# Splitting weight panels into two parts: from two engines to VectorE alone

## The chip, the cores and the metric

One Trainium2 chip, 8 cores. Every core runs the same program on its own 64 prompt tokens and its own sample sequence of 4 tokens. The metric is the device time in microseconds of the slowest core; the kernel before takes 391.09 us (median of 3 runs, 389.41 to 391.76).

## The reference

One layer of a decoder: an mLSTM branch and a convolution branch, merged by gates, then a gated feed-forward network with a width-3 convolution. Reduced to its matrix products:

```python
z = rmsnorm(x) @ w_in                        # q, k, v, o, gates, glu, g_a, g_b
yA = (headnorm(mlstm(q, k, v)) * sigmoid(o)) @ w_mlstm_out
yB = silu(layernorm(causal_dwconv(glu))) @ w_conv_out
x  = x + (sigmoid(g_a) * yA + sigmoid(g_b) * yB) @ w_out
a, gt = split(causal_dwconv(rmsnorm(x) @ w_up))
x  = x + (silu(a) * gt) @ w_down             # then a final rmsnorm
```

Everything is float32.

## The kernel before

All weights stream from HBM in panels of 1 MB, 128 partitions by 2048 float32 columns (`PANEL`). SyncE issues their loads in one fixed order into a ring of 8 places (`ring`; the load is L477). A load waits until TensorE is done with the panel 8 places before.

There are two ways to use a panel. For glu, q and up, TensorE takes float32 weights straight from the ring (L518). The 28 panels v, o, ga, gb, co, mo, out (the list `SPLIT`, numbered m = 0 to 27 in this order, four of each) and the 11 panels of down are split instead into a high and a low part, each of type float32r:

- ScalarE copies the panel to a "hi" place, rounding it (`round_mix`, L952; `round_down`, L959). There are four or five places; a place is free again when TensorE has used the panel in it.
- The remainder, panel minus hi, is written to `ring_rest` by one subtraction. It is divided by columns: VectorE makes the first 1536 (`rest_mix` and `rest_down`, which call `rest`, L1355), GpSimd the last 512 (L1617).
- TensorE waits for all three semaphores of a panel and then runs three products for each block: hi by hi, rest by hi, hi by low (`token_rows`, L548 to L550, 24 matmuls a panel; for down L895 to L897).

The order on each engine is written out by hand. In VectorE's queue the `rest_mix` calls stand between the layernorm of the convolution branch, the head norm (L1442 to L1456), the state update (L1465), the products with the gates (L1487, `add_branches` at L1500 and L1503) and the remainders of activations. In the up stage VectorE runs the width-3 convolution for each of 11 jobs; the last four also do `rest_down` 0 to 3. `rest_down` 4 to 10 follow. GpSimd does only the long convolution, then its quarter of each of the 39 panels in order, with one small copy (L1624) between the mix panels and the down panels. On TensorE the last two down panels (9 and 10) are run as one group, by column pieces, so that the final additions start early.

Of the kernel before, what the change touches and what calls it, by code (L numbers as in the profile page):

```python
# [56 lines left out]
PANEL = KB * 2 * P  # L57
HALF = D // 2

REST_V = PANEL * 3 // 4  # L60
BANKS = 8
POOL_CONV = 5

# [74 lines left out]
def build_program():  # L138
# [234 lines left out]
    with ExitStack() as ctx:  # L373
        bank = [ctx.enter_context(nc.psum_tensor(f"bank{i}", [P, 512], F32)) for i in range(BANKS)]

        def sem(name):
# [16 lines left out]
                 "z_ready", "zs_ready", "ucs_ready", "mix_ready", "x1sq_ready", "x1sum_ready", "root2_ready", "dg2_ready",  # L393
                 "ub_state_set", "fconv_ready", "fsig_ready", "act_ready", "x2_ready", "x2sq_ready", "x2sum_ready",
                 "root3_ready", "rs3_ready", "yg_ready", "y_ready",
                 "mixw_hi_ready", "mixw_lo_ready", "mixw_lo_pool", "downw_hi_ready", "downw_lo_ready", "downw_lo_pool", "down_used", "first_used",
                 "hno_hi_ready", "hno_lo_ready", "uc_hi_ready", "uc_lo_ready", "hA_hi_ready",
                 "mix_hi_ready", "act_hi_ready", "act_lo_ready",
                 "cvo_ready")
# [53 lines left out]
        def part(buf, panel, cols):  # L453

            return buf[:, PANEL_AT[panel] % RING, cols]

        V_COLS, POOL_COLS = slice(0, REST_V), slice(REST_V, PANEL)

        block = ctx.enter_context(nc.Block())

# [39 lines left out]
        def _(pe):  # L500
# [34 lines left out]
            def token_rows(job, panel, hi, lo, ks=range(KB), last=True):  # L535

                m = SPLIT_AT[panel]
                pe.wait_ge(S["mixw_hi_ready"], m + 1)  # L540
                pe.wait_ge(S["mixw_lo_ready"], m + 1)
                pe.wait_ge(S["mixw_lo_pool"], m + 1)
                whi_m = place(m)[0][:, :].rearrange("p (k c) -> p k c", k=KB)
                wlo_m = part(ring_rest, panel, slice(0, PANEL)).rearrange("p (k c) -> p k c", k=KB)
                col = 2 * P * (panel[1] % 2)
                out = of(job)[0:hi.shape[2], col:col + 2 * P]
                for k in ks:
                    mm(out, hi[:, k, :], whi_m[:, k, :], start=k == 0 and col == 0, stop=False)  # L548
                    mm(out, hi[:, k, :], wlo_m[:, k, :], start=False, stop=False)  # L549
                    t = mm(out, lo[:, k, :], whi_m[:, k, :], start=False, stop=k == KB - 1 and col > 0 and last)  # L550
                return t
# [320 lines left out]
            for i in range(KF // 2):  # L872
                if i == 0:
                    for h in range(len(PIECES)):
                        claim(pe, ("down", h))
                pe.wait_ge(S["downw_hi_ready"], i + 1)
                pe.wait_ge(S["downw_lo_ready"], i + 1)
                pe.wait_ge(S["downw_lo_pool"], i + 1)
                pe.wait_ge(S["act_hi_ready"], i + 1)
                pe.wait_ge(S["act_lo_ready"], i + 1)  # L880
                whi_d = down_places[i % DOWN_HI][:, :].rearrange("p (k c) -> p k c", k=2)
                wlo_d = part(ring_rest, ("down", i), slice(0, PANEL)).rearrange("p (k c) -> p k c", k=2)
                weights = [(whi_d, wlo_d)]
                if i == KF // 2 - 2:

                    before = (whi_d, wlo_d)
                    continue
                if i == KF // 2 - 1:
                    weights = [before, (whi_d, wlo_d)]
                for h, cols in enumerate(PIECES):  # L890
                    out = of(("down", h))[0:W, 0:cols.stop - cols.start]
                    for n, (hi, lo) in enumerate(weights):
                        for k in range(2):
                            b = 2 * (i + 1 - len(weights) + n) + k
                            mm(out, act_hi[:, b, :], hi[:, k, cols], start=b == 0, stop=False)  # L895
                            mm(out, act_hi[:, b, :], lo[:, k, cols], start=False, stop=False)  # L896
                            t = mm(out, act_lo[:, b, :], hi[:, k, cols], start=False, stop=b == KF - 1)  # L897
                    if i == KF // 2 - 1:
                        filled(t, ("down", h))
                if i < KF // 2 - 1:  # L900
                    t.then_inc(S["down_used"], 1)
# [278 lines left out]
        def _(v):  # L1180
# [175 lines left out]

            def rest_mix(m):
                v.wait_ge(S["mixw_hi_ready"], m + 1)
                rest(part(ring_rest, SPLIT[m], V_COLS), part(ring, SPLIT[m], V_COLS), place(m)[0][:, V_COLS]).then_inc(S["mixw_lo_ready"], 1)

            def rest_down(i):
                p = ("down", i)
                v.wait_ge(S["downw_hi_ready"], i + 1)
                rest(part(ring_rest, p, V_COLS), part(ring, p, V_COLS), down_places[i % DOWN_HI][:, V_COLS]).then_inc(S["downw_lo_ready"], 1)

            v.wait_ge(S["hno_hi_ready"], 1)
            rest(hno_lo[:, :, :], hno[:, :, V0:GT], hno_hi[:, :, :]).then_inc(S["hno_lo_ready"], 1)
# [218 lines left out]
        @block.gpsimd  # L1586
        def _(g):
            tt = nc.gpsimd.tensor_tensor
            n_chain = [0]

            def link(ins):

                n_chain[0] += 1
                ins.then_inc(pool_chain, 1)
                g.wait_ge(pool_chain, n_chain[0])

            g.wait_ge(pk1_in, 16)
            nc.gpsimd.tensor_copy(upad[:, :, DEC_U:DEC_U + CK - 1], vec1("conv_state").rearrange("p (k t) -> p k t", k=KB)).then_inc(S["conv_state_set"], 1)

            g.wait_ge(S["u_ready"], 4)  # L1600
            g.wait_ge(S["conv_state_set"], 1)
            nc.gpsimd.tensor_copy(cvo[:, 0, :, :], upad[:, :, GP - (CK - 1):GP])
            nc.gpsimd.tensor_copy(cvo[:, 1, :, :], upad[:, :, UPW - (CK - 1):UPW]).then_inc(S["cvo_ready"], 1)

            n = POOL_CONV

            def tap(j):
                return conv_w[:, 0:n, j:j + 1].broadcast_to([P, n, WP])
            link(tt(uc[:, 0:n, 0:WP], upad[:, 0:n, 0:WP], tap(0), ALU.mult))
            for j in range(1, CK):  # L1610
                link(tt(ctmp[:, :, :], upad[:, 0:n, j:j + WP], tap(j), ALU.mult))  # L1611
                link(tt(uc[:, 0:n, 0:WP], uc[:, 0:n, 0:WP], ctmp[:, :, :], ALU.add))  # L1612
            tt(uc[:, 0:n, 0:WP], uc[:, 0:n, 0:WP], vec1("conv_b")[:, 0:n].unsqueeze(2).broadcast_to([P, n, WP]), ALU.add).then_inc(S["uc_pool"], 1)

            def rest(panel, place):
                return tt(part(ring_rest, panel, POOL_COLS), part(ring, panel, POOL_COLS), place[:, POOL_COLS].bitcast(F32), ALU.subtract)  # L1617

            for m, panel in enumerate(SPLIT):
                g.wait_ge(S["mixw_hi_ready"], m + 1)  # L1620
                rest(panel, place(m)[0]).then_inc(S["mixw_lo_pool"], 1)

            full(g, ("out", 1))
            nc.gpsimd.tensor_copy(ub[:, :, :, WP:WP + FK - 1], vec1("ffn_state").rearrange("p (i c t) -> p i c t", i=KF, c=2)).then_inc(S["ub_state_set"], 1)  # L1624
            for i in range(KF // 2):
                g.wait_ge(S["downw_hi_ready"], i + 1)
                rest(("down", i), down_places[i % DOWN_HI]).then_inc(S["downw_lo_pool"], 1)

    return nc

# [152 lines left out]
```

## Time and profile before

| | us |
|---|---|
| median of 3 runs | 391.09 |
| profiled execution, span of the slowest core (7) | 394.0 |
| fastest core of that execution (4) | 388.9 |
| TensorE busy | 373.2 (95%) |
| VectorE busy | 234.1 (59%) |
| ScalarE busy | 157.7 (40%) |
| GpSimd busy | 160.9 (41%) |

The profile page shows one execution on its slowest core. Busy time of TensorE is that of pipelined matmuls; time in which TensorE stands still appears as idle time ahead of an instruction, with the instruction that ended it. The stages on core 7: front, keys and q until 135 us, scores and heads until 168, mix panels (v to out) 168 to 272, up 272 to 352, down 352 to 387, final norm until 394.

### The profile page before, as it was taken

The numbers are of one execution on the slowest core, as the hardware profiler recorded it, in microseconds if no ns is written. First come the engines' busy times: TensorE is split into PE (matmuls) and PEld (weight loads), VectorE is DVE, ScalarE is ACT, GpSimd is POOL, SyncE is SP. The second block draws the span as 40 slices with busy tenths as digits, with TensorE's granted clock in tenths as the row PEclk, the third lists the DMA queues.
The fourth block names the chain that finished last, engine by engine and source line by source line (L and its number), as shares of the span: only waits on it lengthen the run. The fifth ranks groups of instructions, "written<-read, shape, count | busy, mean of one in ns | idle before, by whom it ended". The sixth has DMA issues, their size and how long they took to land.

```text
span 394.0 us, 7691 instructions; the slowest of 8 cores (388.9 to 394.0 us)
## 1 busy us (share of the span) xinstructions
PE 373.2 (95%) x2850; PEld 354.5 (90%) x2850; DVE 234.1 (59%) x422; ACT 157.7 (40%) x228; POOL 160.9 (41%) x109
## 2 busy tenths in 40 slices
PE   2999999999999999999999999999999999999992
PEld 2899899899999997789989999989999999998762
DVE  1112878726433167487678779952456556897953
ACT  2011726632152205196974777522210102335714
POOL 0000088888885001065462969970000000223960
PEclk9999988769798999998889989889999999998887
DMA  6999999920225810036989999995999999889301
GB/s 135 351 327 337 336 324 325 320 111 15 93 108 215 264 59 0 2 106 215 294 264 259 283 345 337 336 318 172 289 337 342 333 356 291 270 303 318 116 2 30
DMA packets 14385, 90.96 MB, mean 231 GB/s; under 512 B 1776, under 2 KB 3184, under 8 KB 4108
## 3 DMA queue, kind: packets, MB, share of 16 engines
q1 hardware_dynamic: 13508, 88.21, 68.4%
q10 hardware_dynamic: 840, 2.25, 2.0%
q8 instruction: 24, 0.39, 0.4%
q14 instruction: 13, 0.11, 0.1%
HBM read 88.65 MB, written 1.81 MB: 230 GB/s over the span
## 4 chain that ended last, share of the span: by engine, by line
PE 66%; DMA 11%; ACT 6%; DVE 6%; issue 4%; POOL 4%; POOLq 1%; SPq 1%; ACTq 0%; DVEq 0%
PE bank L518 25%; DMA xn_sb<-xn 8%; PE bank L548 6%; PE bank L550 5%; PE bank L549 5%; PE bank L741 4%; POOL ring_rest L1617 4%; PE bank L591 3%; PE bank L593 3%; PE bank L592 3%; DMA ring<-w_glu 2%; PE bank L702 2%; ACT hi L952 2%; PE bank L861 2%; DVE ring_rest L1355 1%
## 5 line engine op out<-in xcount | busy, mean ns | idle before, releaser
L1617 POOL TENSOR_TENSOR ring_rest<-ring,hi 128x512 fp32r<-128x512 f32 x37 | 92.2, 2511 | 127.0 <-ACT hi L959 83.6
L1355 DVE TENSOR_TENSOR ring_rest<-ring,hi 128x1536 fp32r<-128x1536 f32 x37 | 80.1, 2185 | 9.4 <-ACT hi L952 7.2
L518 PE MATMUL bank<-uc,ring 128*128 128x96 f32 x640 | 72.2, 276 | 0.0
L518 PEld LDWEIGHTS bank<-uc,ring 128*128 128x128 f32 x640 | 72.1, 193 | 0.0
L952 ACT ACTIVATE hi<-ring 128x2048 fp32r<-128x2048 f32 x26 | 48.8, 1914 | 5.7 <-PE bank L550 5.7
L591 PE MATMUL bank<-xhi,whi 128*128 128x258 f32 x144 | 44.8, 311 | 0.0
L593 PE MATMUL bank<-xhi,wlo 128*128 128x258 f32 x144 | 43.9, 305 | 0.0
L592 PE MATMUL bank<-xlo,whi 128*128 128x258 f32 x144 | 43.9, 305 | 0.0
L1612 POOL TENSOR_TENSOR uc<-uc,ctmp 128x330 f32<-128x330 f32 x30 | 33.0, 1100 | 4.3
L518 PE MATMUL bank<-xog,ring 128*128 128x100 f32 x256 | 32.6, 295 | 1.5 <-DMA ring<-w_glu 1.5
L518 PEld LDWEIGHTS bank<-xog,ring 128*128 128x128 f32 x256 | 32.3, 211 | 1.9 <-issue 1.9
L591 PEld LDWEIGHTS bank<-xhi,whi 128*128 128x128 f32 x144 | 31.1, 216 | 0.2
L592 PEld LDWEIGHTS bank<-xlo,whi 128*128 128x128 f32 x144 | 31.2, 217 | 0.0
L593 PEld LDWEIGHTS bank<-xhi,wlo 128*128 128x128 f32 x144 | 31.1, 216 | 0.0
L1611 POOL TENSOR_TENSOR ctmp<-upad,pk_sb 128x330 f32<-128x330 f32 x30 | 29.1, 968 | 4.6 <-POOL uc L1612 0.5
L548 PE MATMUL bank<-hi,hno_hi 128*70 128x256 f32 (+1 forms) x96 | 28.6, 298 | 1.4 <-DVE ring_rest L1355 1.4
L550 PE MATMUL bank<-hi,hno_lo 128*70 128x256 f32 (+1 forms) x96 | 28.0, 292 | 0.0
L549 PE MATMUL bank<-ring_rest,hno_hi 128*70 128x256 f32 (+1 forms) x96 | 28.0, 292 | 0.0
L959 ACT ACTIVATE hi<-ring 128x2048 fp32r<-128x2048 f32 x11 | 20.8, 1908 | 10.4 <-DMA ring<-w_down 7.0
L1230 DVE TENSOR_TENSOR wlo<-ring,whi 128x1024 fp32r<-128x1024 f32 x9 | 12.6, 1410 | 20.4 <-ACT whi L939 20.3
L895 PE MATMUL bank<-hi,act_hi 128*70 128x256 f32 (+1 forms) x66 | 22.4, 339 | 0.8 <-POOL ring_rest L1617 0.8
L896 PE MATMUL bank<-ring_rest,act_hi 128*70 128x256 f32 (+1 forms) x66 | 22.4, 339 | 0.0
(299 smaller groups left out, 702.4 us busy)
## 6 DMA issues: line engine op xcount, KB each, us to landing
ring<-w_up SPq DMA_DIRECT2D x22, 1024.0 KB, 10.2
ring<-w_down SPq DMA_DIRECT2D x11, 1024.0 KB, 7.7
ring<-w_glu SPq DMA_DIRECT2D x7, 1024.0 KB, 18.8
ring<-w_k SPq DMA_DIRECT2D x4, 1024.0 KB, 29.0
ring<-w_q SPq DMA_DIRECT2D x4, 1024.0 KB, 15.4
ring<-w_v SPq DMA_DIRECT2D x4, 1024.0 KB, 6.0
ring<-w_o SPq DMA_DIRECT2D x4, 1024.0 KB, 6.5
ring<-w_ga SPq DMA_DIRECT2D x4, 1024.0 KB, 6.1
```

The source lines that it names most:

```text
L518: t = mm(out[:, col:col + n], w[:, k, c * P:c * P + P], rhs(panel, k), start=k == 0, stop=k == KB - 1)
L548: mm(out, hi[:, k, :], whi_m[:, k, :], start=k == 0 and col == 0, stop=False)
L549: mm(out, hi[:, k, :], wlo_m[:, k, :], start=False, stop=False)
L550: t = mm(out, lo[:, k, :], whi_m[:, k, :], start=False, stop=k == KB - 1 and col > 0 and last)
L591: mm(out, whi[:, b % 2, k, :], xhi[:, k, half], start=k == 0, stop=False)
L592: mm(out, whi[:, b % 2, k, :], xlo[:, k, half], start=False, stop=False)
L593: t = mm(out, wlo[:, b % 2, k, :], xhi[:, k, half], start=False, stop=k == KB - 1)
L952: fn(place(m)[0][:, :], panel_at(SPLIT[m]), ACT.Copy).then_inc(S["mixw_hi_ready"], 1)
L1355: return tt(dst, x, hi.bitcast(F32), ALU.subtract)
L1611: link(tt(ctmp[:, :, :], upad[:, 0:n, j:j + WP], tap(j), ALU.mult))
L1612: link(tt(uc[:, 0:n, 0:WP], uc[:, 0:n, 0:WP], ctmp[:, :, :], ALU.add))
L1617: return tt(part(ring_rest, panel, POOL_COLS), part(ring, panel, POOL_COLS), place[:, POOL_COLS].bitcast(F32), ALU.subtract)
```

## The change

The columns of GpSimd go to VectorE: one subtraction over all 2048 columns takes the place of 1536 on VectorE and 512 on GpSimd. The two semaphores of GpSimd's part and TensorE's waits on them are gone, GpSimd's loops too. Its copy at L1624 stays, behind its wait for the second `out` job. The order in VectorE's queue is the same, and so is everything on ScalarE, TensorE and SyncE otherwise.

```diff
-REST_V = PANEL * 3 // 4
...
-        V_COLS, POOL_COLS = slice(0, REST_V), slice(REST_V, PANEL)
...
                 pe.wait_ge(S["mixw_hi_ready"], m + 1)
                 pe.wait_ge(S["mixw_lo_ready"], m + 1)
-                pe.wait_ge(S["mixw_lo_pool"], m + 1)
...
                 pe.wait_ge(S["downw_hi_ready"], i + 1)
                 pe.wait_ge(S["downw_lo_ready"], i + 1)
-                pe.wait_ge(S["downw_lo_pool"], i + 1)
...
             def rest_mix(m):
                 v.wait_ge(S["mixw_hi_ready"], m + 1)
-                rest(part(ring_rest, SPLIT[m], V_COLS), part(ring, SPLIT[m], V_COLS), place(m)[0][:, V_COLS]).then_inc(S["mixw_lo_ready"], 1)
+                rest(part(ring_rest, SPLIT[m], slice(0, PANEL)), panel_at(SPLIT[m]), place(m)[0][:, :]).then_inc(S["mixw_lo_ready"], 1)
 
             def rest_down(i):
                 p = ("down", i)
                 v.wait_ge(S["downw_hi_ready"], i + 1)
-                rest(part(ring_rest, p, V_COLS), part(ring, p, V_COLS), down_places[i % DOWN_HI][:, V_COLS]).then_inc(S["downw_lo_ready"], 1)
+                rest(part(ring_rest, p, slice(0, PANEL)), panel_at(p), down_places[i % DOWN_HI][:, :]).then_inc(S["downw_lo_ready"], 1)
...
-            def rest(panel, place):
-                return tt(part(ring_rest, panel, POOL_COLS), part(ring, panel, POOL_COLS), place[:, POOL_COLS].bitcast(F32), ALU.subtract)
-
-            for m, panel in enumerate(SPLIT):
-                g.wait_ge(S["mixw_hi_ready"], m + 1)
-                rest(panel, place(m)[0]).then_inc(S["mixw_lo_pool"], 1)
-
             full(g, ("out", 1))
             nc.gpsimd.tensor_copy(ub[:, :, :, WP:WP + FK - 1], ...).then_inc(S["ub_state_set"], 1)
-            for i in range(KF // 2):
-                g.wait_ge(S["downw_hi_ready"], i + 1)
-                rest(("down", i), down_places[i % DOWN_HI]).then_inc(S["downw_lo_pool"], 1)
```

## Rows read from the trace of the kernel before

**Rows 1.** The view of all cores: span and mean granted TensorE clock

```profile
core 1: 391.6 us, clock 0.959
core 7: 394.0 us, clock 0.916
```

**Rows 2.** Stretches of core 7: busy PE, PEld, DVE, ACT, POOL, then clock, DMA

```profile
230.00:264.00 34.00, 32.75 (x257) 32.29 (x256) 28.41 (x27) 21.48 (x21) 30.09 (x11) 0.87 1.00 339
280.00:335.00 55.00, 55.00 (x495) 55.00 (x494) 33.16 (x134) 7.68 (x17) 0.00 (x0) 1.00 0.98 328
361.00:381.00 20.00, 19.24 (x111) 15.26 (x110) 17.17 (x7) 11.56 (x7) 19.46 (x7) 0.81 0.35 113
```

**Rows 3.** Timeline, PE, core 7: start, duration, instruction, [idle before <-what ended it]

```profile
173.13 0.31 PE L548 MATMUL bank<-hi,SX_hi 128*74 128x256 f32 x1 [0.76 <-POOL ring_rest L1617]
197.57 0.33 PE L548 MATMUL bank<-hi,hno_hi 128*74 128x256 f32 x1 [0.64 <-DVE ring_rest L1355]
208.51 0.31 PE L548 MATMUL bank<-hi,hno_hi 128*70 128x256 f32 x1 [0.73 <-DVE ring_rest L1355]
237.60 0.31 PE L548 MATMUL bank<-hi,uc_hi 128*70 128x256 f32 x1 [0.36 <-POOL ring_rest L1617]
264.00 0.30 PE L548 MATMUL bank<-hi,mix_hi 128*70 128x256 f32 x1 [0.89 <-POOL ring_rest L1617]
381.03 0.46 PE L895 MATMUL bank<-hi,act_hi 128*70 128x512 f32 x1 [0.79 <-POOL ring_rest L1617]
```

**Rows 4.** Instructions on the ring, core 7: duration ns min/median/max, first and last start

```profile
L1355 DVE TENSOR_TENSOR ring_rest<-ring,hi x37: 1741/1759/2853, 170.1 to 376.7; 128x1536 fp32r<-128x1536 f32 x37
L1617 POOL TENSOR_TENSOR ring_rest<-ring,hi x37: 1263/2802/5077, 170.1 to 377.9; 128x512 fp32r<-128x512 f32 x37
...
L1230 DVE TENSOR_TENSOR wlo<-ring,whi x9: 1211/1226/1770, 45.4 to 104.3; 128x1024 fp32r<-128x1024 f32 x9
```

**Rows 5.** Timeline, DVE, core 7

```profile
194.48 2.83 DVE L1355 TENSOR_TENSOR ring_rest<-ring,hi 128x1536 fp32r<-128x1536 f32 x1 [0.17 <-DVE hd L1456]
...
205.47 6.12 DVE L1355 TENSOR_TENSOR ring_rest<-ring,hi 128x1536 fp32r<-128x1536 f32 x3
...
258.28 1.10 DVE L1503 TENSOR_TENSOR mix<-mix,mixb 70x512 f32<-70x512 f32 x1
259.31 3.41 DVE L1355 TENSOR_TENSOR ring_rest<-ring,hi 128x1536 fp32r<-128x1536 f32 x2
...
363.97 15.57 DVE L1355 TENSOR_TENSOR ring_rest<-ring,hi 128x1536 fp32r<-128x1536 f32 x6 [1.33 <-ACT hi L959]
...
385.08 0.69 DVE L1577 TENSOR_TENSOR y_sb<-x,fg 70x512 f32<-70x512 f32 x1
```

**Rows 6.** Timeline, POOL, core 7

```profile
194.43 1.28 POOL L1617 TENSOR_TENSOR ring_rest<-ring,hi 128x512 fp32r<-128x512 f32 x1 [3.16 <-ACT hi L952]
...
234.57 24.27 POOL L1617 TENSOR_TENSOR ring_rest<-ring,hi 128x512 fp32r<-128x512 f32 x9 [3.13 <-ACT hi L952]
259.47 4.38 POOL L1617 TENSOR_TENSOR ring_rest<-ring,hi 128x512 fp32r<-128x512 f32 x1 [0.63 <-ACT hi L952]
...
364.01 16.66 POOL L1617 TENSOR_TENSOR ring_rest<-ring,hi 128x512 fp32r<-128x512 f32 x6 [0.21 <-ACT hi L959]
```

**Rows 7.** Chain that ended last, core 7: start, duration, what

```profile
170.14 2.85 POOL ring_rest L1617
...
205.47 2.79 DVE ring_rest L1355
...
234.57 2.90 POOL ring_rest L1617
```

**Rows 8.** Timeline, ACT, core 7: the first and last down panel rounded

```profile
333.32 1.91 ACT L959 ACTIVATE hi<-ring 128x2048 fp32r<-128x2048 f32 x1 [5.08 <-DMA ring<-w_down]
...
374.03 1.92 ACT L959 ACTIVATE hi<-ring 128x2048 fp32r<-128x2048 f32 x1 [1.24 <-PE bank L897]
```

**Rows 9.** Timeline, PE, core 1, a core at a higher clock

```profile
192.87 0.31 PE L548 MATMUL bank<-hi,hno_hi 128*74 128x256 f32 x1 [1.95 <-DVE ring_rest L1355]
...
256.65 0.46 PE L548 MATMUL bank<-hi,mix_hi 128*70 128x256 f32 x1 [2.40 <-POOL ring_rest L1617]
...
377.25 0.42 PE L895 MATMUL bank<-hi,act_hi 128*70 128x512 f32 x1 [2.42 <-POOL ring_rest L1617]
```

More of the change, by code:

```diff
@@ L395, in build_program @@
                  "root3_ready", "rs3_ready", "yg_ready", "y_ready",
-                 "mixw_hi_ready", "mixw_lo_ready", "mixw_lo_pool", "downw_hi_ready", "downw_lo_ready", "downw_lo_pool", "down_used", "first_used",
+                 "mixw_hi_ready", "mixw_lo_ready", "downw_hi_ready", "downw_lo_ready", "down_used", "first_used",
                  "hno_hi_ready", "hno_lo_ready", "uc_hi_ready", "uc_lo_ready", "hA_hi_ready",
```

## The prediction

> **What bounds the kernel now.** I read the view of the cores first. The eight cores end within a few us of each other although their clocks differ: core 7 is the slowest at clock 0.916, core 1 is only 2.4 us shorter at 0.959 [rows 1]. So a change has to help both kinds of core. Next the stretches of core 7. TensorE is busy in all of the up stage and in 32.75 of 34 us of the late mix stage. In the mix stage GpSimd is nearly as full (30.09 of 34) and VectorE not far behind (28.41) [rows 2]. TensorE is the bound, and what the change can win is TensorE's idle time in front of split panels. The timeline of TensorE has six such places on core 7, 0.36 to 0.89 us each, 4.17 us together; four are ended by GpSimd's part, two by VectorE's [rows 3].
>
> Then I looked at why the remainders come late. GpSimd's 512 columns take 1.26 us at least but 2.80 us in the median; VectorE's 1536 take 1.76 us in the median and up to 2.85 [rows 4]. The pairs show the pattern. At 194.4 GpSimd started first and took 1.28; VectorE, started 0.05 later, took 2.83, which is about 1.76 and the 1.2 us for which GpSimd still ran [rows 5, 6]. At 259.3 VectorE was first: its two instructions took 3.41, and GpSimd's one took 4.38 and ended 1.13 us after VectorE's second [rows 5, 6]. So on these operands the two engines do not work side by side: one stands until the other is through. The division saves no time; a pair costs 2.79 to 2.90 us until both parts are there [rows 7].
>
> **The change part by part.** *The new instruction.* The trace has no 2048-column subtraction. I work it out from two lengths of the same kind, both from the ring and without a neighbour: 1024 columns 1.226 us, 1536 columns 1.759 us [rows 4]. 512 more columns cost 0.533, so 2048 take 2.29 us. The lower bound is the pair's shares without any fixed cost, 2048/1536 of 1.741 less the fixed part that these two lengths give (0.16): 2.27. The upper bound is the mean of the longest case scaled with columns, 2.85 x 2048/1536 = 3.8, which would be so only if the waiting seen today did not come from GpSimd. I take 2.29, since the minimum and the median lie 0.02 apart.
>
> The Trainium skill (VectorE: DVE Perf Modes, section on the TRN2 errata) gives 58 cycles and one for each column for such an instruction, at 0.96 GHz, an estimate of 2.19 us. By it 1536 columns would take 1.66 us, where the trace has 1.759, so the trace does not agree with it. 
>
> *What it adds.* 0.53 us of own work to each of 39 VectorE instructions, 20.7 us. Against it stands the time VectorE stood behind GpSimd, up to 1.1 us an instruction, in remainders and in others such as the addition at 258.28 (1.10 us, where the same shape alone takes 0.69) [rows 5]. VectorE's busy time should hardly change.
>
> *The six places on core 7*, in order; each gain is carried on by TensorE's order, since what VectorE does next hangs on TensorE's results:
> - m=1: both parts start at 170.1, GpSimd's ends after 2.85 [rows 7]. Now 2.29 and 0.04 earlier: 0.60 sooner, within the idle 0.76. **0.60**.
> - m=7: VectorE's 2.83 becomes 2.29 [rows 5], behind the head norm, which hangs on TensorE's v results. **0.54**, within 0.64.
> - m=9: 2.79 becomes 2.29 [rows 7]. **0.50**, within 0.73. The three remainders there take 6.87 for 6.12 [rows 5], but start 1.14 sooner and lack GpSimd's wait, so the third ends no later.
> - m=18: 2.90 becomes 2.29 [rows 7]; the idle time is only 0.36. **0.36**.
> - m=27: before, VectorE's addition took 1.10, then two remainders, and GpSimd's last part ended at 263.85 [rows 5, 6]. Now the addition takes 0.69, so the remainders start at 258.90 and end after 4.58 at 263.48. **0.37** of 0.89. Here VectorE's own work is what is late next.
> - last down pair: six remainders from 363.97. GpSimd ended at 380.67 [rows 6]. VectorE alone needs 13.74, but the last hi part is there only at 375.95 [rows 8], so it ends at 378.24, 2.4 us sooner. TensorE's whole **0.79** goes.
>
> Sum 3.16 us: core 7 would take 390.8 for 394.0. The final norm behind it is unchanged.
>
> *A core at the higher clock.* Core 1 waits longer: 1.95, 2.40 and 2.42 us at the three largest places [rows 9]. There too the first two remainders give 0.60 and 0.54. From m=18 on VectorE has ten remainders (22.9 us) besides the gate products and activation remainders, so it is nearly as slow as a full-clock TensorE, and the 2.40 at m=27 goes only where VectorE's addition is shorter, as on core 7 (0.37); with some of the smaller waits of this stretch I let it win 0.5 us up to m=27. In the down stage all of 2.42 goes (six remainders end 2.9 us sooner, by the same sum as on core 7) and about 0.5 at down panel 4. That is 4.6 us: 387.0 for 391.6.
>
> *The loads.* DMA is busy 98 to 100% of the stretch from 230 to 335 [rows 2], so TensorE could run into it. But the first down panel was rounded at 333.32, as soon as it had landed [rows 8], and TensorE uses it at 352. 19 us of lead cover a shift of 3 to 5 us.
>
> **The number.** The slowest core stays core 7: 390.8/394.0 = 0.992, times 391.09 is 387.9. The runs' median is below the profiled span, so the slower clock may weigh less in them; for cores like core 1 the ratio is 0.988, or 386.5. I take 387.7.
>
> **The rivals.**
> 1. *TensorE's clock takes the gain back.* Core 7 was granted 0.87 and 0.81 in the stretches that wait, and 1.00 in the up stage [rows 2]. If a fuller TensorE were granted less, more of the 3.2 us would be lost. A clock lower by 0.02 over the 120 us of mix and down costs 2.6 us: 390.5. For it: cores with short waits are those with low clocks. Against: the up stage is full at 1.00.
> 2. *VectorE's queue becomes the bound.* If the bookkeeping between TensorE and VectorE is tighter than I worked out in the ten panels from m=18, the 0.37 there turns to nothing and up to 1 us is given back at m=24, where the remainder of the mixed activations stands behind two longer remainders. Core 7 would win 1.8 us: 389.3.
> 3. *Slower: the remainder does not cost 2.29.* If its wait today came from the ring's incoming DMA traffic or the operands and not from GpSimd, it would cost 2.9 us and more. The point from which it decides is what the pair costs today: 2.79 to 2.90 us alone, 2.48 in the pair at m=27 ((263.85 - 258.90)/2). At 2.9 it loses 0.8 at m=27 and about 0.4 us a panel in the full queue from m=18, some 3 us: 394. Against it: 1.76 is the median under the same traffic [rows 4].
> 4. *The waits were covered anyway*, a missing GpSimd only moves TensorE's idle time to ScalarE's hi part, which hangs on TensorE freeing a place: 391. Against it: the gating remainders start only once hi is there and take 2.8 us more [rows 7], so hi is early for TensorE by that much.
>
> **How the numbers follow.** My forecast 0.70 (386.0 to 389.0 by itself), the clock 0.10, VectorE's queue 0.12, slower 0.04, nothing 0.04. The range 385.5 to 390.3 takes in the better bound of full-clock cores with 1 us for scatter, rival 2 and most of rival 1, and leaves out the last two. About 1% (3.9 us) is what a measurement of this kernel can tell from no change; the forecast lies just short of it. Of my forecast's 0.70, about 0.38 lie below 387.2; of the rest nothing. Slower by over 1% means above 395: 0.02. Within 1%: 0.60.
>
> **What would show it.** Right: L1355 at 128x2048 with median 2.29 and maximum within 0.05 of it; L1503 at 0.69; no idle TensorE ahead of m=1 beyond 0.2 us; the last down group without a wait; VectorE busy within 3 us of 234. Right on the limit: a wait of about 0.5 us for VectorE remains at m=27. Wrong: 2048-column remainders above 2.5 us, new waits for VectorE at m=18 to 25, or a lower granted clock in the mix stretches.

## The result, and the profile after

| | before | after |
|---|---|---|
| median, us | 391.08 (389.41 to 391.76, 4 runs) | 380.32 (379.33 to 381.75, 4 runs) |
| ratio | | 0.9706, 95% interval 0.9675 to 0.9737 |
| profiled execution, slowest core | 394.0 | 377.8 |
| TensorE busy | 373.2 | 355.0 |
| VectorE busy | 234.1 | 231.3 |
| GpSimd busy | 160.9 | 66.4 |

The kernel is 10.8 us faster. The forecast was 3.4 us faster, and its range ended at 385.5: the sign was right, the size three times too small, and the time lies outside the range. Ratios here and below leave out, of every kernel, the executions in which the cores of one die ran slower than the rest at a lower clock. Rows of the page after: span, busy times, TensorE's granted clock in 40 slices, and the new subtraction.

```profile
span 377.8 us, 7569 instructions; the slowest of 8 cores (374.9 to 377.8 us)
...
PE 355.0 (94%) x2850; PEld 337.6 (89%) x2850; DVE 231.3 (61%) x422; ACT 157.5 (42%) x228; POOL 66.4 (18%) x70
...
PEclk9999899989999999999999999999999999999997
...
L1350 DVE TENSOR_TENSOR ring_rest<-ring,hi 128x2048 fp32r<-128x2048 f32 x37 | 83.4, 2287 | 7.4 <-ACT hi L947 5.9
```

VectorE's busy time fell by 2.8 us although it took over 20 us of columns. TensorE's fell by 18.2 us although it runs the same 2850 matmuls, so they ran faster: its clock counts in this result. The view of all cores, against [rows 1]:

```profile
core 1: 375.0 us, clock 0.993
...
core 7: 377.8 us, clock 0.986
```

TensorE's timeline on core 7, all its waits for a remainder of 0.1 us or more from 160 us on (start, duration, instruction, [idle before <- what ended it]). They answer to [rows 3]:

```profile
168.27 0.31 PE L544 MATMUL bank<-hi,SX_hi 128*74 128x256 f32 x1 [0.17 <-DVE ring_rest L1350]
191.13 0.31 PE L544 MATMUL bank<-hi,hno_hi 128*74 128x256 f32 x1 [1.30 <-DVE ring_rest L1350]
246.37 0.31 PE L544 MATMUL bank<-hi,mix_hi 128*70 128x256 f32 x1 [0.76 <-DVE mix_lo L1350]
252.17 0.31 PE L544 MATMUL bank<-hi,mix_hi 128*70 128x256 f32 x1 [0.50 <-DVE ring_rest L1350]
```

The waits at m=9, m=18 and at the last down pair are gone, and m=1 is down to 0.17. The down stage has no wait for a remainder at all. At m=7 the wait is longer than it was on core 7 [rows 3], 1.30 for 0.64, but shorter than on core 1 [rows 9], 1.95. That was the first sign that core 7 of the profile before was a poor core to add up on.

Durations of the new instruction (min/median/max), then VectorE's timeline at the end of the mix stage, against [rows 4] and [rows 5]:

```profile
L1350 DVE TENSOR_TENSOR ring_rest<-ring,hi x37: 2277/2286/2294, 165.8 to 361.6; 128x2048 fp32r<-128x2048 f32 x37
...
240.37 0.69 DVE L1498 TENSOR_TENSOR mix<-mix,mixb 70x512 f32<-70x512 f32 x1
240.98 4.57 DVE L1350 TENSOR_TENSOR ring_rest<-ring,hi 128x2048 fp32r<-128x2048 f32 x2
245.46 0.44 DVE L1350 TENSOR_TENSOR mix_lo<-bank,mix_hi 128x280 fp32r<-128x280 f32 x1
```

2.286 us with a spread of 17 ns, and the addition (L1503 before, now L1498) at 0.69: neither is stretched any more. The 0.76 us wait at 246.37 is for `mix_lo`, queued behind two whole remainders. That is rival 2's mechanism, at its place, but small.

Last, windows of core 7: of the profile before (first two rows) and of the profile after. Columns are window, busy PE, PEld, DVE, ACT, POOL, then clock, DMA.

```profile
45.00:80.00 35.00, 34.02 (x255) 32.97 (x253) 27.12 (x34) 19.18 (x33) 26.96 (x27) 0.81 0.98 329
...
188.00:211.00 23.00, 21.63 (x154) 20.52 (x153) 17.12 (x20) 15.87 (x20) 10.81 (x6) 0.87 0.93 286
```

```profile
45.00:80.00 35.00, 33.57 (x279) 32.42 (x278) 27.14 (x36) 19.40 (x33) 26.85 (x26) 0.99 0.98 326
...
188.00:211.00 23.00, 21.58 (x169) 20.65 (x168) 20.67 (x18) 16.32 (x14) 0.00 (x0) 1.00 0.98 284
```

Core 7 was at 0.81 already from 45 to 80 us, where the change touches nothing. So part of what the two profiles differ in is not the change's. Two theories stood after this:

- **T1, the waits alone.** GpSimd's reads stretch VectorE's subtractions; without them TensorE waits less, and that is the whole gain.
- **T2, the waits and the clock behind them.** TensorE's longer waits are each followed by a stretch at half clock, which goes with them.
- Rivals: the gain comes from GpSimd doing less of anything (its writes, its semaphores), or from one half of the change only, or from an execution before that ran at a low clock.

### The profile page after: what moved, and what is told of

It is laid out like the page before. It is cut to its first block, busy times and chain, and to the rows that moved or that the text cites. A ratio compares the mean times of both kernels' runs of the same rounds, so it can differ in the third digit from the quotient of the medians.

```text
span 377.8 us, 7569 instructions; the slowest of 8 cores (374.9 to 377.8 us)
## 1 busy us (share of the span) xinstructions
PE 355.0 (94%) x2850; PEld 337.6 (89%) x2850; DVE 231.3 (61%) x422; ACT 157.5 (42%) x228; POOL 66.4 (18%) x70
## 4 chain that ended last, share of the span: by engine, by line
PE 70%; DMA 11%; DVE 8%; issue 5%; ACT 4%; SPq 1%; DVEq 0%; ACTq 0%
PE bank L515 25%; DMA xn_sb<-xn 9%; PE bank L544 5%; PE bank L545 4%; PE bank L546 4%; PE bank L737 4%; DVE ring_rest L1350 4%; PE bank L587 3%; PE bank L892 3%; PE bank L890 3%; PE bank L891 3%; PE bank L589 3%; PE bank L588 3%; DMA ring<-w_glu 2%; PE bank L698 2%
## 5 line engine op out<-in xcount | busy, mean ns | idle before, releaser
L1350 DVE TENSOR_TENSOR ring_rest<-ring,hi 128x2048 fp32r<-128x2048 f32 x37 | 83.4, 2287 | 7.4 <-ACT hi L947 5.9
L587 PE MATMUL bank<-xhi,whi 128*128 128x258 f32 x144 | 42.2, 293 | 0.0
L589 PE MATMUL bank<-xhi,wlo 128*128 128x258 f32 x144 | 41.5, 288 | 0.0
L588 PE MATMUL bank<-xlo,whi 128*128 128x258 f32 x144 | 41.4, 287 | 0.0
L544 PE MATMUL bank<-hi,hno_hi 128*70 128x256 f32 (+1 forms) x96 | 27.4, 285 | 1.4 <-DVE ring_rest L1350 1.3
L587 PEld LDWEIGHTS bank<-xhi,whi 128*128 128x128 f32 x144 | 27.9, 194 | 0.2
L588 PEld LDWEIGHTS bank<-xlo,whi 128*128 128x128 f32 x144 | 28.0, 194 | 0.0
L589 PEld LDWEIGHTS bank<-xhi,wlo 128*128 128x128 f32 x144 | 27.9, 194 | 0.0
L1225 DVE TENSOR_TENSOR wlo<-ring,whi 128x1024 fp32r<-128x1024 f32 x9 | 12.3, 1381 | 18.2 <-ACT whi L934 18.0
L1151 ACT ACTIVATE sgf<-cva 128x140 f32<-128x140 f32 x11 | 3.5, 318 | 45.2 <-DVE cva L1551 45.2
L1551 DVE SCALAR_TENSOR_TENSOR cva<-ub,pk_sb,cva 128x70 f32<-128x70 f32 x88 | 19.8, 287 | 2.3
```

The lines of the kernel that those rows point to most:

```text
L587: mm(out, whi[:, b % 2, k, :], xhi[:, k, half], start=k == 0, stop=False)
L588: mm(out, whi[:, b % 2, k, :], xlo[:, k, half], start=False, stop=False)
L589: t = mm(out, wlo[:, b % 2, k, :], xhi[:, k, half], start=False, stop=k == KB - 1)
L1350: return tt(dst, x, hi.bitcast(F32), ALU.subtract)
```

## The experiments

Each kernel is timed against the kernel before on the same chip. Diffs are against the kernel after where nothing else is said.

### Both kernels once more

No edit.

> The kernel before, unchanged, on the chip of this call, to read its clock once more. The result was 10.8 us better than before where 3.4 were forecast, and the granted clock of the changed kernel is 0.98 to 0.99 on all cores where the profile of before has 0.92 to 0.97. Theory A (the clock belongs to the change): here again stretches at 0.81 and at half clock in the mix and down stages, mean clock 0.92 to 0.97, time about 391. Theory B (the 0.81 stretches belong to that one execution or chip): a clock of 0.97 or more here and 387 us or less, the rest of the difference being waits and half-clock stretches behind them.

> The changed kernel, on the same chip. Theory A: 380 us, clock 0.98 to 0.99, ratio 0.97. Theory B: the same time, but closer to the kernel before of this call (ratio 0.98 or more).

Measured: before 390.76 us, ratio to 13 more runs of itself 0.9996 (0.9965 to 1.0027); after 379.04 us, ratio 0.9699 (0.9647 to 0.9750). The gain is the same. Neither theory of these expectations holds: the profiled clock of before again, 0.969 to 0.982, is above theory A's, and its time is not theory B's 387. In these 23 runs of the kernel before (388.3 to 393.3 us) no core's mean clock was under 0.965. The low clock of cores 4 to 7 in the profile before, 0.916 to 0.928, was thus one execution's, and the time was the same without it. Everything below is read against this second profile of the kernel before ("before again") and of the change ("after again").

TensorE's timeline of before again, core 1, its waits of 0.4 us or more from m=1 on:

```profile
166.66 0.31 PE L548 MATMUL bank<-hi,SX_hi 128*74 128x256 f32 x1 [0.76 <-POOL ring_rest L1617]
190.17 0.31 PE L548 MATMUL bank<-hi,hno_hi 128*74 128x256 f32 x1 [1.95 <-DVE ring_rest L1355]
246.14 0.30 PE L548 MATMUL bank<-hi,mix_hi 128*70 128x256 f32 x1 [0.46 <-POOL ring_rest L1617]
252.40 0.46 PE L548 MATMUL bank<-hi,mix_hi 128*70 128x256 f32 x1 [2.39 <-POOL ring_rest L1617]
353.15 0.42 PE L895 MATMUL bank<-hi,act_hi 128*70 128x512 f32 x1 [0.51 <-DVE act_lo L1355]
356.62 0.42 PE L895 MATMUL bank<-hi,act_hi 128*70 128x512 f32 x1 [0.49 <-POOL ring_rest L1617]
373.51 0.42 PE L895 MATMUL bank<-hi,act_hi 128*70 128x512 f32 x1 [2.48 <-POOL ring_rest L1617]
```

All eight cores now look like this one: 1.95 or 1.96 at m=7, 2.38 to 2.40 at the end of the mix stage, 1.89 to 2.49 at the last down pair. In the stretch from 165 us on core 1 waits 9.7 us for remainders and sums (the seven rows, 9.04, and two of 0.39 and 0.27), in after again 2.64 (0.17, 1.29, 0.67, 0.51): 7.1 us less. What comes behind such a wait is what the prediction did not look at. Windows of 10 us behind m=7, cores 0 and 1 of before again, whose waits differ by 0.01 us:

```profile
189.15:199.15 10.00, 10.00 (x59) 9.52 (x60) 6.68 (x10) 6.68 (x5) 6.42 (x4) 0.83 0.76 220
```

```profile
190.17:200.17 10.00, 10.00 (x72) 9.51 (x73) 8.20 (x11) 6.69 (x5) 7.84 (x4) 1.00 0.95 299
```

Core 0 got 59 matmuls done, core 1 72. Behind the longest wait of the mix stage, core 1 in before again, and behind its last one in after again:

```profile
252.40:262.40 10.00, 10.00 (x63) 10.00 (x64) 0.69 (x1) 0.64 (x2) 1.09 (x1) 0.71 0.34 113
```

```profile
248.70:258.70 10.00, 10.00 (x87) 10.00 (x88) 2.04 (x4) 1.45 (x4) 0.26 (x1) 1.00 0.89 284
```

63 matmuls for 87. The matmuls themselves show the lower of the two levels, 1.2 GHz for 2.4. Before again, panel m=26:

```profile
252.66 0.41 PE L549 MATMUL bank<-ring_rest,mix_hi 128*70 128x256 f32 x1
...
256.50 0.41 PE L549 MATMUL bank<-ring_rest,mix_hi 128*70 128x256 f32 x1
```

After again, matmuls of the same size, panel m=27:

```profile
248.85 0.28 PE L545 MATMUL bank<-ring_rest,mix_hi 128*70 128x256 f32 x1
...
250.37 0.28 PE L546 MATMUL bank<-hi,mix_lo 128*70 128x256 f32 x1
```

They start every 0.213 us (252.66 to 256.50 in 18 steps) instead of every 0.117 (248.85 to 250.37 in 13), so each costs 0.096 us more.

The two parts can be told apart, as one group of cores fell to half clock and another did not. The time from the first matmul of m=1 to that of the state update (which contains m=7), and from the first transposition of the mixed activations to that of the layer's output (the mix end, which holds the `out` panels m=26 and 27), core by core, from TensorE's timelines:

| us | core 0 | 1 | 2 | 3 | 4 | 5 | 6 | 7 |
|---|---|---|---|---|---|---|---|---|
| m=7 stretch, before again | 27.89 | 26.36 | 26.36 | 27.90 | 27.90 | 26.37 | 27.47 | 27.80 |
| m=7 stretch, after again | 25.71 | 25.71 | 25.69 | 25.70 | 25.69 | 25.71 | 25.70 | 25.70 |
| mix end, before again | 19.23 | 20.35 | 20.36 | 17.71 | 19.25 | 17.69 | 20.42 | 17.69 |
| mix end, after again | 16.02 | 16.01 | 16.01 | 15.99 | 16.01 | 15.99 | 16.34 | 16.32 |

At m=7 the cores that kept their clock lose 0.66 us (26.36 less 25.70), exactly 1.95 less 1.29, the wait. The five that fell lose 1.1 to 1.5 us more; where it is 1.1, on core 6, another 0.4 follows in the next stretch. At the mix end those that kept it lose 1.7 us (17.69 less 16.01; the wait went down by 1.88 at most), and falling costs another 1.5 us on cores 0 and 4 and 2.7 on cores 1, 2 and 6. After the change no core falls at either place.

By the same marks the whole gain has these parts (medians of the eight cores):

| us | before again | after again | gain |
|---|---|---|---|
| start to m=1 | 165.62 | 165.47 | 0.15 |
| m=1 to state update | 27.63 | 25.70 | 1.93 |
| to first convolution output | 27.97 | 28.02 | -0.05 |
| to transposition of the mixed activations | 20.78 | 19.75 | 1.03 |
| to transposition of the layer's x | 19.24 | 16.01 | 3.23 |
| to first down matmul (up stage) | 81.93 | 81.93 | 0.00 |
| down stage | 34.25 | 28.23 | 6.02 |
| final norm | 9.79 | 9.76 | 0.03 |

Sum 12.3 us, beside 11.7 between the two medians of the runs. T1 alone does not reach it: it has the 7.1 us of shorter waits. The clock closes the sum. Before again, core 1 spends 10.2 us at half clock between m=1 and the last down matmul, which costs 5.1 us, and after again none; 7.1 and 5.1 are 12.2, and core 1 is 11.9 us shorter from m=1 on. On each of the eight cores the same sum (waits 6.5 to 8.9 us, clock 1.7 to 6.8) comes within 0.5 us of what was measured.

Where the wait at the mix end stood is seen in TensorE's timeline. Before again (core 1) the wait that ended at 252.40 comes right behind the transpositions (L571), so at m=26:

```profile
248.98 1.03 PE L571 MATMUL bank<-pk_sb,mix 70*128 70x96 f32 x8
```

After again m=26 runs at once, and 0.51 is left ahead of m=27:

```profile
245.74 1.03 PE L567 MATMUL bank<-pk_sb,mix 70*128 70x96 f32 x8
246.54 0.34 PE L544 MATMUL bank<-hi,mix_hi 128*70 128x256 f32 x1
...
248.70 0.31 PE L544 MATMUL bank<-hi,mix_hi 128*70 128x256 f32 x1 [0.51 <-DVE ring_rest L1350]
```

The reason is one instruction of GpSimd. It started its part of m=26 at 247.2 and needed 5.05 us: VectorE ran an addition and two remainders until 251.13, and GpSimd was done 1.13 us after them. Before again, core 1, from 246 to 252 us, min/median/max:

```profile
L1617 POOL TENSOR_TENSOR ring_rest<-ring,hi x2: 1290/3170/5051, 246.0 to 247.2; 128x512 fp32r<-128x512 f32 x2
```

The down stage is the largest term. Of it, 0.4 to 2.4 us on seven of the cores is a wait that the prediction did not have: at the fourth down panel (number 3, counted from 0) TensorE waits for VectorE, whose remainder of that panel stands inside the last convolution job (the profile names `act_lo`, the instruction behind it). The jobs were slower beside GpSimd's subtractions. VectorE's timeline on core 1 before again, with the remainder of one job, its four multiplications and the next job's remainder; then GpSimd at the same time; then after again:

```profile
336.40 1.75 DVE L1355 TENSOR_TENSOR ring_rest<-ring,hi 128x1536 fp32r<-128x1536 f32 x1
...
338.90 1.94 DVE L1554 TENSOR_SCALAR cva<-ub,pk_sb 128x70 f32<-128x70 f32 x4
...
343.65 1.75 DVE L1355 TENSOR_TENSOR ring_rest<-ring,hi 128x1536 fp32r<-128x1536 f32 x1
```

```profile
338.85 1.26 POOL L1617 TENSOR_TENSOR ring_rest<-ring,hi 128x512 fp32r<-128x512 f32 x1 [5.53 <-ACT hi L959]
```

```profile
327.13 2.28 DVE L1350 TENSOR_TENSOR ring_rest<-ring,hi 128x2048 fp32r<-128x2048 f32 x1
...
330.16 1.00 DVE L1549 TENSOR_SCALAR cva<-ub,pk_sb 128x70 f32<-128x70 f32 x4
...
333.97 2.28 DVE L1350 TENSOR_TENSOR ring_rest<-ring,hi 128x2048 fp32r<-128x2048 f32 x1
```

A job takes 6.84 us for 7.25, although its remainder is 0.53 us longer; the two together are the 0.94 us by which the four multiplications are shorter. All of that is in the first of the four, 1.26 us for 0.32, although a multiplication reads one large operand and not two. Why the wait differs so much from core to core is not shown.

### One half of the change alone

Against the kernel before. `mix_only`:

```diff
-                pe.wait_ge(S["mixw_lo_pool"], m + 1)
...
-                rest(part(ring_rest, SPLIT[m], V_COLS), ...)
+                rest(part(ring_rest, SPLIT[m], slice(0, PANEL)), ...)
...
-            for m, panel in enumerate(SPLIT):
-                g.wait_ge(S["mixw_hi_ready"], m + 1)
-                rest(panel, place(m)[0]).then_inc(S["mixw_lo_pool"], 1)
```

> VectorE makes the whole remainder of the 28 mix panels; the 11 down panels stay divided with GpSimd. If the gain is that of waits alone, this gives 1.7 to 2.4 us. If half-clock stretches behind the long waits count (on core 1 at 192 and at 256 us), it gives 3 us more: 385 or so for 391. If the whole fall of the clock hangs on GpSimd's part, most of the 10.8 us: 382.

`down_only` is the same edit for `rest_down`, `downw_lo_pool` and GpSimd's last loop.

> Only the 11 down panels are made by VectorE alone, the mix panels stay divided. Waits alone: 0.8 us on a slow-clock core, 2.9 us on a full-clock core. With the half-clock stretch behind the 2.4 us wait at the last group (3.4 to 5 us of matmuls at half speed): 4 to 5 us. The two halves of the change should add up to about the whole if they act each by itself.

Measured: 0.9819 (0.9770 to 0.9868) and 0.9848 (0.9787 to 0.9909). That is 7.1 and 6.0 us of 391.56, and 13.0 together where the whole change gives 11.8 on the same chip: within the intervals the halves add up. The segments agree, each changes in its own stage only: `mix_only` has 25.70, 19.75 and 16.01 us in the three mix segments and 34.00 in the down stage; `down_only` has 27.89, 20.78 and 18.48, and 28.22. The wait at the fourth down panel is in `mix_only` (0.2 to 2.3 us on seven cores) and on no core in `down_only`, so it belongs to the divided down panels.

### The lock kept, without anybody waiting for it

GpSimd again runs 39 subtractions over 512 columns, at the same points of its queue, but of a constant with itself into a place of its own; nobody waits for them. `write_only` has a memset of the same place, `nc.gpsimd.memset(spare..., 0.0)`, in both loops instead; it reads nothing. The views of the operands are shortened here to `...`.

```diff
+            for m, panel in enumerate(SPLIT):
+                g.wait_ge(S["mixw_hi_ready"], m + 1)
+                link(tt(spare..., ones..., ones..., ALU.subtract))
             full(g, ("out", 1))
...
+            for i in range(KF // 2):
+                g.wait_ge(S["downw_hi_ready"], i + 1)
+                link(tt(spare..., ones..., ones..., ALU.subtract))
```

> VectorE makes the whole remainder as in the change, and TensorE waits for it alone. GpSimd still does one 512-column subtraction for each of the 39 panels, at the same moments, on data of its own that nobody needs or waits for. If VectorE and GpSimd exclude each other on such operands, VectorE's 2048 columns take 2.29 us alone and up to 3.4 us behind GpSimd, TensorE's waits are as long as before or longer (m=7: 1.3 + 1.1 = 2.4 us), half-clock stretches follow them, and the gain of the change is gone: 389 to 394 us. If what counts is only that TensorE no longer waits for GpSimd, this runs as the changed kernel does, 379 to 380.

> As before, but GpSimd's useless instruction is a fill of the same 512 columns, which reads nothing. Exclusion by what the two engines read: VectorE stays at 2.29 us and the time at 379 to 381. If any activity or power of GpSimd slows the others, the time lies above 382 and the granted clock below the changed kernel's 0.98.

Measured: reading 0.9996 (0.9963 to 1.0028), writing 0.9665 (0.9628 to 0.9702). With reads on GpSimd the whole gain is gone, although no engine hangs on them; with writes it is whole. Page of the reading kernel, then of the writing one:

```profile
L1614 POOL TENSOR_TENSOR spare<-ones 128x512 f32<-128x512 f32 x28 | 76.2, 2721 | 57.6 <-ACT hi L948 35.1
L1351 DVE TENSOR_TENSOR ring_rest<-ring,hi 128x2048 fp32r<-128x2048 f32 x37 | 96.2, 2635 | 3.4 <-ACT hi L948 2.5
```

```profile
L1351 DVE TENSOR_TENSOR ring_rest<-ring,hi 128x2048 fp32r<-128x2048 f32 x37 | 83.3, 2287 | 7.0 <-ACT hi L948 6.0
...
L1614 POOL MEMSET spare<- 128x512 f32 x28 | 14.7, 526 | 110.3 <-ACT hi L948 86.4
```

The columns that GpSimd computed were worth nothing; what its instructions cost was VectorE's time, 0.35 us a remainder in the mean (2635 less 2287). On core 1 of the writing kernel 32 of the 39 memsets ran beside one of VectorE's remainders, and no remainder took over 2.32 us. So the exclusion of the prediction holds, and it is GpSimd's subtraction that excludes, not its memset. That the reading makes the difference is an inference: the memset is also the shorter instruction, 0.53 us for 1.04 at least. The Trainium skill (SBUF — State Buffer, "Who interferes with whom") states this rule: a VectorE instruction with two inputs in SBUF contends with a GpSimd instruction that reads SBUF, not with one that only writes it. The two runs agree with both halves of it, 2635 and 2287 ns.

The reading kernel's TensorE on core 1 waits 2.21 us at m=7 and 3.13 at the last down pair. All eight cores fell to half clock behind the first, seven behind the second; behind waits of 1.06 and 1.6 us in the mix stage none did.

### The waits put back, without GpSimd

If the waits carry the gain, they bring the time back by whatever they are made of. `filler(n)` is n subtractions of 512 columns on VectorE that nobody needs; GpSimd stays idle.

```diff
+            filler(1)
             rest_mix(7)
...
+            filler(2)
             rest_mix(27)
...
+                if i == KF // 2 - 1:
+                    filler(4)
                 rest_down(i)
```

> The changed kernel with GpSimd idle, but TensorE's three long waits are made again by useless 512-column subtractions on VectorE: one ahead of the remainder of m=7 (wait 1.3 + 0.86 = 2.2 us), two ahead of m=27 (0.5 + 1.7 = 2.2 us), four ahead of the last down panel (3.4 less 1.0 us of lead = 2.4 us). Waits by themselves add 0.9 + 1.7 + 2.4 = 5.0 us: 384. If long waits are followed by stretches at half clock, as in the kernel before, each adds 1.7 us or more on top: 388 to 390, with granted clock 0.5 for some us behind them in most cores.

> The changed kernel with one of its waits lengthened: two useless 512-column subtractions on VectorE ahead of the remainder of m=27 make TensorE's wait there 2.1 to 2.2 us for 0.5. The other waits stay short (1.3 at m=7, none at the last down panel). The wait itself adds 1.7 us: 381. If a stretch at half clock follows it, it adds another 1.7 to 3.4 us: 383 to 384, and the granted clock falls on most cores behind this wait and nowhere else in the mix and down stages.

`one_wait` has only the filler ahead of `rest_mix(27)`.

Measured: 0.9906 (0.9873 to 0.9939), and 0.9763 (0.9731 to 0.9794) for the one wait. The three waits cost 2.4 points of the 3.35 that the writing kernel won on the same chip, 9.3 us (388.57 for 379.27), and 8.0 us in their own segments (2.2, 2.4 and 3.3). They are themselves longer by only 0.8, 1.7 and about 2.1 us, 4.6 together; in the stretches behind them stands the low clock, on seven cores behind the first and on four behind each of the others. On core 1 they are 2.10 us (until 189.44), 2.17 (until 253.61) and 2.04 (until 370.13), and behind them the windows read:

```profile
253.61:263.61 10.00, 10.00 (x73) 10.00 (x74) 1.58 (x4) 0.72 (x2) 0.20 (x1) 0.83 0.57 201
189.44:199.44 10.00, 10.00 (x59) 9.52 (x60) 7.20 (x10) 6.54 (x5) 0.00 (x0) 0.83 0.81 263
370.13:375.00 4.87, 4.87 (x17) 2.97 (x18) 0.26 (x1) 0.00 (x0) 0.00 (x0) 0.65 0.00 0
```

`one_wait` is the cleanest price. Its m=27 wait is 2.08 to 2.17 us for 0.41 to 0.51, and its mix end takes 19.20 us for 16.01: 3.2 us for a wait longer by 1.65. The three cores that kept their clock there take 18.1 to 18.4, the five that fell 19.2 to 19.9. Part of this spread is another wait, the one at m=24: on cores 3 to 7 it is 1.01 to 1.43 us, for 0.67 on core 1 of after again, and on four of them it is a wait for ScalarE's hi part. With the growth of both waits taken off, the three cores are at 16.0 us again (within 0.05), and each of the five is 1.5 us above that: this is what the low clock cost. Its later segments are those of after again to 0.03 us. T1 is refuted and T2 stands: with GpSimd idle, a long wait alone brings the low clock back.

### The share of GpSimd

Against the kernel before:

```diff
-REST_V = PANEL * 3 // 4
+REST_V = PANEL // 2
```

In `eighth` it is `PANEL * 7 // 8`.

> The kernel before with a bigger part on GpSimd: 1024 columns there (2.4 us alone), 1024 on VectorE (1.23 us). If the two engines worked side by side, a panel would take about 2.4 us, less than the 2.8 of before, and the time would be 389 or so. If they exclude each other, a pair costs 3.5 us or more: TensorE's waits grow by 0.7 us at each gated panel and the mix stage becomes bound by the pair, 398 to 410.

> The kernel before with a smaller part on GpSimd: 256 columns there, 1792 on VectorE (2.02 us). Exclusion: a pair costs about 2.02 + 0.65 = 2.6 us, between 2.8 (before) and 2.29 (change); TensorE's waits at m=7, m=27 and the last down pair fall to about 1.8, 1.5 and 1.1 us, and the time lies between the two kernels, 383 to 388. If the fall of the clock behind long waits is part of it, the time drops by more than the waits do.

Measured: GpSimd's half 1.0480 (1.0425 to 1.0536), its eighth 0.9786 (0.9743 to 0.9829). With the quarter at 1 and nothing at 0.970 the time falls with each step that takes columns from GpSimd. One half, about 412 us, was slower than the 398 to 410 that were expected. Pages of half, then of eighth:

```profile
L1617 POOL TENSOR_TENSOR ring_rest<-ring,hi 128x1024 fp32r<-128x1024 f32 x37 | 117.0, 3187 | 117.2 <-ACT hi L959 82.9
L1355 DVE TENSOR_TENSOR ring_rest<-ring,hi 128x1024 fp32r<-128x1024 f32 x37 | 82.5, 2255 | 9.9 <-ACT hi L952 6.6
```

```profile
L1617 POOL TENSOR_TENSOR ring_rest<-ring,hi 128x256 fp32r<-128x256 f32 x37 | 79.7, 2172 | 131.2 <-ACT hi L959 84.8
L1355 DVE TENSOR_TENSOR ring_rest<-ring,hi 128x1792 fp32r<-128x1792 f32 x37 | 80.4, 2209 | 7.1 <-ACT hi L952 5.7
```

VectorE's row is nearly the same for 1024, 1792 and, after the change, 2048 columns (2255, 2209, 2287 ns): with fewer columns of its own it stands the longer beside GpSimd. At one half that is 1.03 us a remainder (2255 less the 1226 of 1024 columns alone, [rows 4]). At one half TensorE waits at 0.3 us or more before 21 groups on core 1. With the eighth the m=7 wait is 1.67 us, and no core falls behind it or at any other place from m=1 to the last down matmul. But between the first convolution output and the transposition of the mixed activations it is worse than before, 22.99 us for 20.77: seven cores have a new wait of 1.11 us there for GpSimd's part, and five a second one of 1.44 to 1.47.

### Tries at something better

The 1.3 us at m=7 stay because `rest_mix(7)` stands behind the head norm in VectorE's queue. `panel7` moves it, and ScalarE's `round_mix(7)`, ahead:

```diff
             round_mix(6)
+            round_mix(7)
...
-            round_mix(7)
...
             rest_mix(6)
+            rest_mix(7)
...
-            rest_mix(7)
```

> The changed kernel with the hi part and the remainder of panel m=7 made ahead of the head norm instead of behind it, in the idle time of 1.95 us that VectorE has there. TensorE's largest wait that is left, 1.3 us at m=7, goes. If TensorE is still the bound behind it, 1.0 to 1.3 us less than the changed kernel: 378. If the loads (ScalarE waits for them at mo and out) or VectorE's full queue from m=18 to 27 are the bound, the gain is given back there: 379 to 380.

`panel79` moves `rest_mix(9)` ahead of the eight state updates too.

> Panel 7 ahead of the head norm gave nothing: TensorE's wait of 1.3 us at m=7 was gone, but one of 1.4 us stood at m=9, whose remainder is behind the eight state updates on VectorE. Here the remainder of m=9 is made ahead of these updates as well. If that was the whole of it, 0.6 to 1.3 us less than the changed kernel: 378. If the wait moves on again to m=10, or the full queue from m=18 on takes the gain, 379 to 380.

Measured: 0.9708 (0.9654 to 0.9763) and 0.9697 (0.9671 to 0.9722), beside 0.9699: nothing won. In `panel7` the wait is gone at m=7 and stands at m=9. Core 1:

```profile
196.65 0.31 PE L544 MATMUL bank<-hi,hno_hi 128*70 128x256 f32 x1 [1.41 <-DVE ring_rest L1350]
```

`panel79` wins 1.5 us ahead of the state update (24.22 for 25.70) and gives 1.56 back behind it (29.57 for 28.01). There TensorE now waits for the state updates, which VectorE begins later. Core 1:

```profile
197.14 0.31 PE L544 MATMUL bank<-hi,hno_hi 128*70 128x256 f32 x1 [1.69 <-DVE cs_sb L1461]
```

In both, what is taken out of one place in VectorE's queue comes back at the next. Nothing that ran is faster than the change beyond the intervals.

## Why the prediction was wrong

Step by step, as the prediction put them:

- **The new instruction, 2.29 us: right.** 2.286, maximum 2.294. The Trainium skill (VectorE: DVE Perf Modes, section on the TRN2 errata) has, beside the row that the prediction drew on, a formula for a float32 tensor_tensor add, (N+151)/0.96 in ns, an estimate of 2.291 at 2048 columns. The trace agrees with it, and not with the 2.19 of the other.
- **The two engines do not work side by side: right**, shown by the reading and the writing kernel. VectorE's busy time unchanged within 3 us: right (231.3 for 234.1).
- **m=1, m=7, m=9, m=18, last pair: right.** m=1 fell from 0.76 to 0.17 (0.60 worked out), m=7 on a full-clock core from 1.95 to 1.29 (0.54 worked out), the others are gone, and 0.4 to 0.8 us remains at m=27 on every core.
- **Adding up on core 7: the step that failed first.** Its short waits [rows 3] were those of an execution in which its matmuls ran at 0.81 for long stretches, so that VectorE had more time. In the same execution cores 0 to 3, at 0.96, waited 1.95 to 1.97 us at m=7, cores 4 to 7, at 0.92, 0.64 to 0.67. Of the time of the kernel before that was no fair picture: before again has the waits of core 1 [rows 9] on all eight cores, at the same total. The prediction had core 1's rows and a sum of 4.6 us for them, but gave it hardly any weight.
- **Core 1's own sum, 4.6 us where its segments give 12: two terms mis-sized.** "The 2.40 at m=27 goes only where VectorE's addition is shorter, as on core 7 (0.37)": on a core like core 1 that wait does not stand at m=27 but at m=26, in front of GpSimd's single 5.05 us instruction, and two remainders were charged to it where TensorE needs one. It went from 2.39 to nothing, with 0.5 new at m=27: 1.9 us instead of 0.37. The down stage was put at 2.9 and gave 6.0: missed were the wait at the fourth panel, for VectorE's slower convolution jobs, and the clock behind the last wait. The 0.5 us that the prediction had at down panel 4 is another wait, that of the fifth panel, 0.49 before again, and it went as worked out.
- **"TensorE's idle time in front of split panels is what the change can win": the step that failed most.** The idle time was priced at its own length. Behind each wait of 1.9 us and more stood a stretch at half clock on some or all cores, which cost 1.5 to 2.7 us each in the mix stage on the cores that fell. Of the 12.3 us, about 7 are waits; the other 5 are this.
- **Rival 1 had the clock, with the wrong sign.** A fuller TensorE was granted more, not less: 0.98 to 0.99 after. The profile before had the sign to read: the up stage, the fullest, stood at 1.00 [rows 2].
- Rival 2 is seen (nearly all the waits of 0.4 to 1.1 us at m=24 and m=27 are for VectorE's queue), without turning the gain. Rivals 3 and 4 are refuted by 2.286 us and by the ratio.
- **The loads: right for the down panels, not for `out`.** The up stage has no change. But ScalarE now waits for loads before it rounds `out` panels (4.4 us in four instances on core 7), a place that the prediction did not look at, and some cores pay for it. After, core 5, at m=24, where the other seven wait 0.67 to 1.07 us for `mix_lo`:

```profile
245.03 0.31 PE L544 MATMUL bank<-hi,mix_hi 128*70 128x256 f32 x1 [1.61 <-ACT hi L947]
```

Open: why the four cores of one die stood at 0.81 in the one execution profiled first; no run was made for it. And why, behind equal waits of 1.95 us, five cores fell and three did not.

## What to carry to other kernels

Subtractions of two float32 operands from SBUF, on VectorE and GpSimd at once, were no parallel work here: VectorE alone takes 2.29 us for a panel, the kernel was slower at each share that GpSimd was given (an eighth, a quarter, a half), and VectorE's other instructions paid too. Do not price a TensorE wait of about 2 us at its own length alone, as the matmuls behind it may run at half clock: 4.6 us of added waits cost 8.0 here, and one longer by 1.65 cost 3.2. The gain can then be large even where some of the wait stays, as the 1.29 us at m=7 did. Add up on a core whose clock is that of most runs, and look at a stretch that the change does not touch before the slowest core of one profile is taken as typical.

## What the runs showed that was not expected

- A wait of 1.95 us was followed by half clock on 5 of 8 cores, one of 2.1 on 7, one of 2.2 on 8 (at m=7, in three kernels), while waits of 1.29 (after again) and 1.67 us (eighth) at the same place were followed by it on none. The length alone does not decide it: in the down stage of before again a wait of 1.93 us on core 3 was followed by half clock, and one of 2.36 us on core 2 was not.
- One wait, made longer by 1.65 us, cost 3.2 us in its segment; the kernel's ratio is 0.9763, for 0.9699 without it.
- GpSimd's 512-column subtraction of constants, which nobody waits for, costs the whole kernel 3.3 points; its memset of the same 512 columns (526 ns each, 39 of them) costs nothing that can be measured.
